# A hybrid SSD/MLA/GLA encoder on one core: y products of the SSD heads issued by pairs, alternating between column halves

### What is the reference?

```python
def step(state, inp):
    xc, dtc, bc, cc = inp
    acum = jnp.cumsum(dtc * a, axis=1)
    diff = acum[:, :, None] - acum[:, None, :]
    decay = jnp.exp(jnp.where(causal, diff, -jnp.inf))
    cb = jnp.einsum('blgn,bsgn->blsg', cc, bc)
    scores = cb[..., None] * decay * dtc[:, None]
    y = jnp.einsum('blsge,bsgep->blgep', scores, xc)
    y = y + jnp.einsum('blgn,bgepn->blgep', cc, state) * jnp.exp(acum)[..., None]
...
y_fwd = ssd_scan(xs, dt[:, :, 0], a[0], b_in, c_in)
y_bwd = flip_seq(ssd_scan(flip_seq(xs), flip_seq(dt[:, :, 1]), a[1], flip_seq(b_in), flip_seq(c_in)))
y = y_fwd + y_bwd + xs * d_skip...
y = y * silu(z)          # then a norm by group of 8 heads
```

### What was edited?

The y products of heads 2c and 2c + 1 are issued together: for each request and each of the four blocks, first the even head's matmul, whose output lies in partitions 0 to 63, and then the odd head's, in partitions 64 to 127. Their operands, sizes, number and banks stay as they were. TensorE waits for the masked scores of both heads before the first matmul of the pair, and `y_mm` is counted twice at the pair's end. The broadcasts are issued by twos: those of heads 2c + 2 and 2c + 3 stand directly ahead of pair c, and the broadcast of head 2 is no longer ahead of the loop. The other engines' programs are unchanged.

```diff
--- before.py
+++ after.py
@@ -1134,36 +1134,38 @@
                                  start=False, stop=True).then_inc(sem("a_mm"), 1)
 
         def pe_ssd(pe):
-            def y(n):
-
-                c, u = n // 2, n % 2
-                pe.wait_ge(sem("ssd_m"), n + 1)
-                pe.wait_ge(sem("ssd_mb"), n + 1)
-                if c >= 2 and u == 0:
+            def ys(c):
+
+                pe.wait_ge(sem("ssd_m"), 2 * c + 2)
+                pe.wait_ge(sem("ssd_mb"), 2 * c + 2)
+                if c >= 2:
                     pe.wait_ge(sem("ssd_y"), 2 * c - 3)
                 for r in range(NREQ):
 
                     parts = ((0, 0, 0, 0, 256), (1, 1, 0, 128, 384), (0, 1, P, 256, 384), (1, 0, 0, 0, 128))
                     for i, (d, s, l0, a, b) in enumerate(parts):
-                        at, x_at = (d * 2 + r) * 384, (d * NBLK + 2 * r + s) * D + n * HDIM
-                        last = nc.tensor.matmul(bank[4 + c % 2][u * HDIM:(u + 1) * HDIM,
-                                                                r * SEQ + l0:r * SEQ + l0 + b - a],
-                                                xdt[:, x_at:x_at + HDIM], ebuf[n % 4][:, at + a:at + b],
-                                                start=i == 0, stop=i == 3)
-                last.then_inc(sem("y_mm"), 1)
+                        for u in range(2):
+                            n = 2 * c + u
+                            at, x_at = (d * 2 + r) * 384, (d * NBLK + 2 * r + s) * D + n * HDIM
+                            last = nc.tensor.matmul(bank[4 + c % 2][u * HDIM:(u + 1) * HDIM,
+                                                                    r * SEQ + l0:r * SEQ + l0 + b - a],
+                                                    xdt[:, x_at:x_at + HDIM], ebuf[n % 4][:, at + a:at + b],
+                                                    start=i == 0, stop=i == 3)
+                            if r == 1 and i == 3:
+                                last.then_inc(sem("y_mm"), 1)
 
             pe.wait_ge(sem("hin_u"), 24)
             pe_spread(pe, 1, True)
-            pe_spread(pe, 2)
             pe.wait_ge(sem("xdt_dve"), NBLK)
             pe.wait_ge(sem("xdt_pool"), NBLK)
-            for n in range(HEADS):
-                if n + 3 < HEADS:
-                    pe_spread(pe, n + 3)
-                if n == 8:
+            for c in range(HEADS // 2):
+                if c + 1 < HEADS // 2:
+                    pe_spread(pe, 2 * c + 2)
+                    pe_spread(pe, 2 * c + 3)
+                if c == 4:
                     pe.wait_ge(sem("xdt_pool"), 3 * NBLK)
-                y(n)
-                if n == 13:
+                ys(c)
+                if c == 6:
                     pe.wait_ge(sem("ssd_acc"), 3)
                     nc.tensor.matmul(bank[6][:], ones[:, 0:P], group_rstd[0][:], start=True, stop=True).then_inc(
                         sem("ssd_ss"), 1)
```

### What does the profiler show before the change?

How to read it: one execution, slowest core, us unless ns; L and a number is a source line. 1 busy time by engine, 2 the same in 40 slices (tenths; PEclk the granted TensorE clock), 3 DMA queues, 4 the chain that set the end, 5 groups by cost and what they waited for, 6 DMA issues and landing times.

```text
span 1461.5 us, 16755 instructions
## 1 busy us (share of the span) xinstructions
PE 1395.4 (95%) x6722; PEld 1149.7 (79%) x6722; DVE 829.6 (57%) x1011; ACT 645.0 (44%) x983; POOL 637.8 (44%) x291
## 2 busy tenths in 40 slices
PE   6999798898999999999999999998999999999997
PEld 6778565677889888888888977887798888888886
DVE  5656488564007999888100755345247998885003
ACT  4543465555234544344223465534445444443221
POOL 2345486103551464544555244421723554545550
PEclk9999899999999999999999999988999999999999
DMA  5222100112322333323332312211113233233331
GB/s 189 81 87 87 36 1 1 37 29 79 94 87 87 101 90 98 101 87 93 94 97 92 113 58 87 87 44 44 58 59 116 87 100 100 88 98 94 92 92 58
DMA packets 36686, 117.77 MB, mean 81 GB/s; under 512 B 3840, under 2 KB 8320, under 8 KB 36608
## 3 DMA queue, kind: packets, MB, share of 16 engines
q1 hardware_dynamic: 35888, 114.63, 25.4%
q10 hardware_dynamic: 720, 2.06, 0.4%
HBM read 114.58 MB, written 2.10 MB: 80 GB/s over the span
## 4 chain that ended last, share of the span: by engine, by line
PE 77%; DVE 7%; ACT 3%; issue 1%; POOL 0%; DVEq 0%; ACTq 0%
PE bank L311 23%; PE bank L313 22%; PE bank L312 22%; PE bank L1149 2%; PE bank L1282 1%; PE bank L1283 1%; PE bank L1758 1%; DVE ebuf L1015 1%; DVE ebuf L1022 1%; PE bank L1305 1%; DVE xres L558 1%; PE bank L401 1%; ACT prob L1354 1%; PE bank L1740 0%; DVE m_ffn L551 0%
## 5 line engine op out<-in xcount | busy, mean ns | idle before, releaser
L294 POOL TENSOR_TENSOR wlo<-raw,whi 128x1024 fp32r<-128x1024 f32 (+2 forms) x216 | 528.7, 2461 | 708.2 <-ACT whi L288 708.2
L311 PE MATMUL bank<-xw_hi,whi 128*128 128x512 f32 (+1 forms) x1360 | 516.8, 380 | 16.2 <-DVE xw_lo L577 12.9
L313 PE MATMUL bank<-xw_hi,wlo 128*128 128x512 f32 (+1 forms) x1360 | 506.4, 372 | 0.0
L312 PE MATMUL bank<-xw_lo,whi 128*128 128x512 f32 (+1 forms) x1360 | 506.0, 372 | 0.0
L288 ACT ACTIVATE whi<-raw 128x1024 fp32r<-128x1024 f32 (+2 forms) x217 | 220.7, 1023 | 224.3 <-DMA raw<-in_fout 113.7
L311 PEld LDWEIGHTS bank<-xw_hi,whi 128*128 128x128 f32 x1360 | 259.8, 191 | 67.7 <-issue 17.3
L312 PEld LDWEIGHTS bank<-xw_lo,whi 128*128 128x128 f32 x1360 | 259.7, 191 | 47.5 <-issue 3.6
L313 PEld LDWEIGHTS bank<-xw_hi,wlo 128*128 128x128 f32 x1360 | 259.5, 191 | 45.5
L530 DVE RECIPROCAL small<-small 128x2 f32<-128x2 f32 (+1 forms) x12 | 2.0, 170 | 351.6 <-ACT small L467 337.5
L634 DVE SCALAR_TENSOR_TENSOR cbuf<-ubuf,par,cbuf 128x510 f32<-128x510 f32 x100 | 170.8, 1708 | 3.5
L630 DVE SCALAR_TENSOR_TENSOR cbuf<-ubuf,par,cbuf 128x510 f32<-128x510 f32 x100 | 152.2, 1522 | 0.6 <-ACT cbuf L664 0.6
(11 more groups left out here) (252 smaller groups left out, 1485.6 us busy)
## 6 DMA issues: line engine op xcount, KB each, us to landing
raw<-in_fin SPq DMA_DIRECT2D x88, 512.0 KB, 3.6
raw<-in_fout SPq DMA_DIRECT2D x32, 448.0 KB, 3.3
raw<-in_gin SPq DMA_DIRECT2D x25, 512.0 KB, 3.6
raw<-in_hin SPq DMA_DIRECT2D x24, 512.0 KB, 3.6
raw<-in_hout SPq DMA_DIRECT2D x16, 512.0 KB, 3.6
raw<-in_fout SPq DMA_DIRECT2D x16, 512.0 KB, 3.5
raw<-in_gout SPq DMA_DIRECT2D x8, 512.0 KB, 3.8
xres<-in_x SPq DMA_DIRECT2D x8, 256.0 KB, 8.5
```

Source lines behind the costliest of these rows:

```text
L294: engine.tensor_tensor(wlo[s][:, 0:n], raw[s][:, 0:n], whi[s][:, 0:n].bitcast(F32), ALU.subtract).then_inc(w_lo, 1)
L311: first = nc.tensor.matmul(out_ap, wh, ah, start=start, stop=False)
L312: nc.tensor.matmul(out_ap, wh, al, start=False, stop=False)
L313: return first, nc.tensor.matmul(out_ap, wl, ah, start=False, stop=stop)
```

### How fast was the old version?

| | us |
|---|---|
| device time, median of 3 | 1461.85 |
| profiled execution, own time | 1463.31 |
| its span | 1461.5 |
| TensorE busy | 1395.4 (95%) |
| VectorE busy | 829.6 (57%) |
| ScalarE busy | 645.0 (44%) |
| GpSimd busy | 637.8 (44%) |
| y products (line 1149), 256 matmul records | 46.0 busy |
| first y product starts, last ends, from the span's start | 183.45, 246.2 |
| the four broadcast matmuls between y of heads 0 and 1 | 188.35 to 189.47, the next y's start |
| mean granted TensorE clock | 0.976 of full speed |

### Did it help?

The kernel now needs 1.4% more time.

The kernel after takes 1480.4 us, the median of four runs (1479.98 to 1482.29), against 1461.8 us before: a ratio of 1.0136, with a 95% interval of 1.0121 to 1.0151, or +18.6 us. The profiled execution took 1480.78 us with a span of 1479.0 us, 17.5 us over that of before.

What follows compares the result with a forecast made beforehand. TensorE and VectorE were taken to pace each other in the SSD stage. A start near 187, 48 us of pairs and 51 us of gaps gave +40 us, weighed with +12 to +31: 1493 us, range 1470 to 1512.

Steps and rivals of the forecast that it cites:

- The lead is spent, and each cycle is serial, with six gaps: SSD stage: VectorE's one-head lead goes; products, broadcasts and two heads of VectorE work run in series, with six serial gaps.
- A gap is 8.5 us: Between pairs of y products: about 1.0 us of broadcasts, then 7.5 us of VectorE work; six gaps are 51 us.
- A pair of products is 6 us: TensorE's y products: 6 us a pair, between 2.5 and up to 7.5 us; eight pairs are 48 us.
- the limit that the weight loads set: TensorE's y products: 32 weight loads of 0.141 us limit a pair to 4.5 us, unless they overlap too.
- The gaps bring the half clock: TensorE, idle about 7 us a cycle, should restart at the half clock, at up to 7.5 us a pair.
- The sum: SSD stage: start near 187, plus 48 us of pairs and 51 us of gaps, ends at 286 against 246, +40 us.
- The first pair's start: SSD stage: the first pair of y products starts near 187 us, behind head 1's mask product.
- a case with full overlap at the full clock: TensorE's y products: column halves overlap fully at the full clock, 2.5 us a pair, making the total +12 us.
- The other side: SSD stage: products and loads overlap, clock stays up, six gaps each 2.5 us shorter: +12 - 15, about 1459 us.
- Later stages shift by the same: Stages after the SSD stage move by the same time as its end; no separate size was given.

### Why the total was right, and which steps were not

The change makes the two heads of a pair one unit on TensorE, although VectorE's program was written for a lead of one head. The prediction said that this costs more than anything on TensorE can return, and gave 1493 us with a range of 1470 to 1512; measured were 1480.4 us.

The main cause of the measured 18.6 us is the serial circle: products of a pair, broadcast, exponents and masks of two heads on VectorE, products of the next pair. A cycle of two heads went from 8.2 to 12.05 us; another 3.3 us had passed before the first pair could start. With only VectorE's order altered, so that the masks of a pair no longer wait for the products of the pair before, and TensorE's program as in the change, a cycle took 7.75 us and the kernel 1457.7 us, 0.27% under the kernel before. That VectorE order wasn't run on the kernel before, so how much of the 1457.7 us is owed to the pairs isn't shown. Two things decide how much the circle costs, and both were measured: with the gaps filled by added matmuls, which keep the clock up, the kernel was 0.75% slower than the one before and not 1.36%, so a little under half of the loss is the half clock behind each gap; and with the products of a pair issued head by head it took 1494.0 us, 2.34% more than before, so the alternating halves give back about 14 us that are already in the result.

Step by step:

- *The lead is spent, and each cycle is serial, with six gaps.* Right. In the kernel after VectorE does nothing beside the first six pairs of products but gate the pair before, and its wait for the broadcasts went from 4.3 to 27.1 us.
- *A gap is 8.5 us: 1.0 for broadcasts and 7.5 for VectorE.* Mis-sized. It is 7.1 us at the mean, 1.2 us of it until VectorE starts, and six gaps are 42.8 us and not 51. The 7.5 us were a sum of the records' mean lengths, but records of one engine overlap: in the chain of the kernel after, VectorE's share from 192.57 to 198.50 us is 5.9 us, where four exponent instructions of 0.407 us at the mean cover 1.4 us and not 1.6. Masks and one-hot copies were also shorter than before (1.020 and 0.471 us at the mean against 1.111 and 0.519), some 0.4 us a pair.
- *A pair of products is 6 us.* Mis-sized. The eight pairs took 4.65, 5.39, 4.37, 5.39, 4.24, 5.36, 4.38 and 2.82 us, 36.6 in all and not 48. The prediction left open whether the halves run side by side; they do, at either clock: at a granted clock of 0.50 a pair took 5.39 us, while at 0.55 a single head of the kernel before had taken 4.97 us, and at the full clock it is 2.82 us a pair against 2.81 a head. It also took 4.5 us as the limit that the weight loads set unless they overlap too; they do overlap, 32 loads in 2.58 us.
- *The gaps bring the half clock.* Right. In the kernel after the granted clock was 0.50 in the products from 198.54 to 203.90 us, behind 5.1 us in which TensorE was idle, and 0.71 over four cycles where it was 1.00 before. The Trainium skill's page "TensorE: Matmul & The Clock Gate", Part 1, says of this: "the default state is throttled, and activity releases the throttle"; the trace agrees: the granted clock was 0.50 behind the idle stretch and 1.00 for the last pair, right behind other products, with 5.39 and 2.82 us for the same work.
- *The sum.* It forecast an end of the stage at 286 us, 40 us later than before, which the prediction brought down to 31 for the chance of overlap. Measured is 267.15, 21 us later: 11.4 us less of products, 8.2 less of gaps, 1.0 more for the norm product ahead of the last pair. The first pair's start, 186.74 us, was as forecast (187). Both mis-sized terms were too large, so nothing cancelled, and the bare sum would have been 22 us off. The forecast came nearer because the prediction weighed the sum against a case with full overlap at the full clock (+12 us). That weighing was a judgement and not a term, and its +31 us was still 12 us above the 18.6 measured.
- *The other side: overlap in products and loads, the clock staying up, and gaps 2.5 us shorter.* The overlaps came, and the gaps were 1.4 us shorter; the clock did not stay up.
- *Later stages shift by the same.* Nearly: the 21 us at the end of the products were 19.2 us at the end of the first mixer and 17.5 us in the span. Part of the remaining difference may lie in the second layer, where the granted clock was 0.91 over the 110 us from 960 us in the kernel after and 0.86 over the 110 us from 940 us in the kernel before. Why it was higher there wasn't tried.

The broadcast was named in the prediction beside the exponent buffers as what VectorE waits for. With the broadcast issued one head earlier again, the kernel took 1468.0 us, 0.60% over the one before, so the broadcast's place made up over half of the loss: a gap was 1.0 us shorter, and the pairs behind it ran at more of the full clock (that part is also in the share of the half clock above, so the two shares don't add up to the whole). VectorE still began only 0.1 us behind the end of the products, though: it is the buffers, freed by a pair at its end, that close the circle, together with exponents of the next pair standing ahead of the masks of this one in VectorE's program.

### What carries over to other kernels?

When two units of work are merged into one on an engine, redraw the circle of waits with the merged unit: with four buffers a pair in use and a pair in the making leave no lead, and a program order on another engine that was right for single units becomes the serial link. Price the merged kernel as a sum of all engines in the circle, with the clock that TensorE has after the gap, and take durations of an engine from rows where its neighbours are as idle as they will be. Then look for the order that puts work which depends on nothing new ahead of work that waits: here it turned a kernel 1.36% slower into one 0.27% faster. With TensorE's products head by head the same order gave 1464.5 us: VectorE then waited three times, 5.5 us in all, to gate a pair whose products weren't done, ahead of the next exponents.

### What did the runs show of the hardware?

Float32 matmuls of 128 rows by 64 columns that alternate between the lower and the upper half of the columns run side by side: 32 records took 2.82 us at the full clock, and 5.03 us in the kernel before, with the heads one after the other, 1.78 times as long. The Trainium skill's page "TensorEngine Tiling (Array Packing)", Key Properties, states that different tiles can execute weight loads and matmuls in parallel; the trace agrees for both.

The weight loads of the last pair, in the kernel after:

```profile
264.33 2.58 PEld L1150 LDWEIGHTS bank<-ebuf,xdt 128*64 128x64 f32 x32 [0.76 <-issue]
```

These are 32 loads in 2.58 us, one every 81 ns, while a single one lasts 133 to 137 ns in the same stretch. The kernel before, at the full clock too, needed 4.79 us from the first to the last of the same loads:

```profile
241.17 4.79 PEld L1149 LDWEIGHTS bank<-ebuf,xdt 128*64 128x64 f32 x32 [1.64 <-DVE ebuf L1022]
```

The single matmul records have the same lengths there as here (272 to 431 and 272 to 430 ns, median 326 in both): what changed is how many are in flight.

At the half clock the side-by-side pair took 5.39 us, 1.91 times the 2.82 us at the full clock. A gap that costs the clock thus took back what running the halves side by side had gained: such a pair took longer than the 5.03 us of two heads in a row at the full clock.
